# Second-layer expert gathers spread over the steps without them, with longer rings for picks and weights

## The edit

The first 544 second-layer gathers (17 blocks of 32, those of tiles 0, 1, sample, 2 and 3) were issued at steps 40 to 583, one in each step. They are now issued at steps 40 + v * 800 // 544, so 0.68 per step up to step 839. The later 256 keep their steps. The ring of transposed picks grows from 3 to 8 blocks, the ring of transposed weights from 2 to 6, since a block waits longer. The spreading of weights, the matmuls, the loads of `x1` and the ends of tiles follow the gathers' new steps. For room, two small buffers now share space: `g_o` is loaded directly in place of `subln`, and one of the two `picksT` lies in `dist`.

```diff
-def by_row(step):
-    return not PASSED[0] <= step < PASSED[1]
...
+def row_step(v):
+    return v if v < PASSED[0] else v + PASSED[1] - PASSED[0]
+
+def v_step(v):
+    return V_LAG + (v * PASSED[1] // PASSED[0] if v < PASSED[0] else row_step(v))
+
+V_AT = {v_step(v): v for v in range(V_SLOTS)}
+IDX_RING, W_RING = 8, 6
...
 def tile_end(at):
-    return FIRST[at + 1] * TOPK - 1 + V_LAG
+    return v_step(v_of(FIRST[at + 1] * TOPK) - 1)
...
-        self.idxT = [keep(f"G_idxT{i}", [P, BLOCK], I32) for i in range(3)]
+        self.idxT = [keep(f"G_idxT{i}", [P, BLOCK], I32) for i in range(IDX_RING)]
...
-        self.wT = [keep(f"G_wT{i}", [P, BLOCK]) for i in range(2)]
+        self.wT = [keep(f"G_wT{i}", [P, BLOCK]) for i in range(W_RING)]
...
-        self.picksT = [sb(ctx, f"T_picksT{i}", [P, 3, P]) for i in range(n)]
+        self.picksT = [sb(ctx, "T_picksT", [P, 3, P]), self.dist[:, 3 * P:6 * P].rearrange("p (j k) -> p j k", k=P)]
...
-            if k >= V_LAG and by_row(k - V_LAG):
-                self.gather_v(pool, v_of(k - V_LAG))
+            if k in V_AT:
+                self.gather_v(pool, V_AT[k])
...
-            if b >= 2:
-                dve.wait_ge(self.z_made, b - 1)
+            if b >= W_RING:
+                dve.wait_ge(self.z_made, b - W_RING + 1)
             dve.drain()
-            dve.transpose(self.wT[b % 2][:, :], self.weights[b % 2][:, :]).then_inc(self.w_turned, 1)
+            dve.transpose(self.wT[b % W_RING][:, :], self.weights[b % 2][:, :]).then_inc(self.w_turned, 1)
...
-        x1_at = {TOPK * FIRST[at] + 58: at for at in range(TILES) if at not in STREAMED}
+        spread_at = {v_step(BLOCK * b + 3) - 8: b for b in range(V_SLOTS // BLOCK)}
+        x1_at = {v_step(v_of(TOPK * FIRST[at])) + 18: at for at in range(TILES) if at not in STREAMED}
...
-            if c == 2 and n % 2 == 0 and 2 <= n <= GROUPS_ALL and by_row(TOPK * (n - 2)):
-                self.spread(act, n - 2)
+            if k in spread_at:
+                self.spread(act, spread_at[k])
...
-            v = k - V_LAG
-            if v >= 0 and v % 4 == 3 and v < U_SLOTS and by_row(v):
-                self.weigh_rows(pe, v)
+            if k in V_AT and V_AT[k] % 4 == 3:
+                self.weigh_rows(pe, V_AT[k] // 4)
```

More of the change, by code:

```diff
@@ L227 @@
 V_SLOTS = U_SLOTS - (PASSED[1] - PASSED[0])
-def by_row(step):
-    return not PASSED[0] <= step < PASSED[1]
 def v_of(step):
     return step - max(0, min(step, PASSED[1]) - PASSED[0])
+def row_step(v):
[3 more added lines that the diff above has]
+V_AT = {v_step(v): v for v in range(V_SLOTS)}
+assert len(V_AT) == V_SLOTS
+IDX_RING, W_RING = 8, 6
 class Ring:
@@ L290, in memory @@
         self.g_o, self.neg_lam = keep("g_o", [P, VD]), keep("neg_lam", [P, 1])
-        self.lam_sum, self.lam_exp, self.subln = keep("lam_sum", [P, 2]), keep("lam_exp", [P, 2]), keep("subln", [P, VD])
+        self.lam_sum, self.lam_exp = keep("lam_sum", [P, 2]), keep("lam_exp", [P, 2])
         self.A, self.C, self.D, self.E, self.F = [], [], [], [], []
@@ L744, in gather_v @@
         j = QUADS * (m % 4) + m // 4
-        self.gather(pool, self.v_rows[ring.slot[v]], self.a["peer_v"], self.idxT[b % 3][:, j:j + 1], self.v_in[ring.slot[v]])
+        self.gather(pool, self.v_rows[ring.slot[v]], self.a["peer_v"], self.idxT[b % IDX_RING][:, j:j + 1], self.v_in[ring.slot[v]])
     def chunk_masks(self, pool):
@@ L802, in inputs_sp @@
                 eng.dma_start(self.lam_in[:, k, :], a[name].to_broadcast([P, DDH])).then_inc(self.later_in, 16)
-            eng.dma_start(self.subln[:, :], a["diff_subln"].to_broadcast([P, VD])).then_inc(self.later_in, 16)
+            eng.dma_start(self.g_o[:, :], a["diff_subln"].to_broadcast([P, VD])).then_inc(self.later_in, 16)
             eng.dma_start(self.b_gate[:, :, :], a["b_gate"].rearrange("p (b e) -> p b e", e=DC)).then_inc(self.later_in, 16)
@@ L1150, in constants_dve @@
         dve.drain().then_inc(self.lam_summed, 1)
-        dve.tensor_scalar(self.g_o[:, :], self.subln[:, :], 1.0 - LAM_INIT, None, ALU.mult)
+        dve.tensor_scalar(self.g_o[:, :], self.g_o[:, :], 1.0 - LAM_INIT, None, ALU.mult)
         dve.wait_ge(self.act_made, 1)
@@ L2081, in rank @@
                 dve.drain()
-                dve.transpose(self.idxT[v_of(TOPK * m) // BLOCK % 3][:, :], self.idx[m // 2 % 2][:, :]).then_inc(self.idx_turned, 1)
+                dve.transpose(self.idxT[v_of(TOPK * m) // BLOCK % IDX_RING][:, :], self.idx[m // 2 % 2][:, :]).then_inc(self.idx_turned, 1)
     def gate(self, dve, m):
@@ L2147, in finish_sum @@
         x1 = self.x1
-        dve.wait_ge(self.weighed, v_of(tile_end(t) + 1 - V_LAG) // 4)
+        dve.wait_ge(self.weighed, v_of(TOPK * FIRST[t + 1]) // 4)
         dve.wait_ge(self.x1_in, PIECES[t + 1])
@@ L2216, in gate_exp, with spread @@
         act.activation(self.egate[:, :], self.best[:, :], ACT.Exp, bias=self.nbest[:, 0:1], accum_out=self.esum[:, 0:1]).then_inc(self.gate_exped, 1)
-    def spread(self, act, n):
-        b = v_of(TOPK * n) // BLOCK
-        z, first = self.zw[b % 2], 4 if GROUP[n][1] == SAMPLE else 0
+    def spread(self, act, b):
+        z, first = self.zw[b % 2], 4 if GROUP[row_step(BLOCK * b) // TOPK][1] == SAMPLE else 0
         act.wait_ge(self.w_turned, b + 1)
@@ L2226, in spread @@
             act.wait_ge(self.weighed, QUADS * (b - 1))
-        src = self.wT[b % 2][:, :].rearrange("p (g i) -> p g i", i=QUADS)
+        src = self.wT[b % W_RING][:, :].rearrange("p (g i) -> p g i", i=QUADS)
         for q in range(4):
@@ L2281, in experts_pe, with weigh_rows @@
             yield
-    def weigh_rows(self, pe, step):
-        at, quad = GROUP[step // TOPK][0], v_of(step) // 4
+    def weigh_rows(self, pe, quad):
+        at = GROUP[row_step(4 * quad) // TOPK][0]
         b, i = divmod(quad, QUADS)
-        first, last_of = step == TOPK * FIRST[at] + 3, step == TOPK * FIRST[at + 1] - 1
+        first, last_of = 4 * quad == v_of(TOPK * FIRST[at]), 4 * quad + 4 == v_of(TOPK * FIRST[at + 1])
         if i == 0:
```

## The program it belongs to

```python
def _peer(h, wq, subkeys, u, v):             # 8 heads, 16 picks each, 16,384 experts of 1,024 numbers
    q = (t @ wq).reshape(-1, 8, 2, 128)
    sc = einsum("thjd,hjnd->thjn", q, subkeys)
    s1, i1 = top_k(sc[:, :, 0], 16); s2, i2 = top_k(sc[:, :, 1], 16)
    best, sel = top_k(s1[..., :, None] + s2[..., None, :], 16)
    idx = ...                                 # i1 * 128 + i2 of the selected
    g = softmax(best)
    ue, ve = u[idx], v[idx]                   # first layer, second layer
    a = gelu(einsum("thkd,td->thk", ue, t))
    return einsum("thk,thkd->td", g * a, ve)
x = x + _peer(rmsnorm(x), ...)
```

## The kernel as it stood

| what | value |
|---|---|
| median of 3 runs | 4042.79 us (4038.18 to 4051.02) |
| profiled execution, its time | 4051.47 us |
| its span | 4049.7 us |
| busy PE, DVE, ACT, POOL | 3174.0, 2501.0, 912.7, 2166.8 us |
| gathers of first and second layer | 1,056 and 800 |
| DMA moved, mean | 1306.97 MB, 323 GB/s |

### One profiled run, no edit

How to read it: one execution, slowest core, us unless ns; L and a number is a source line. 1 busy time by engine, 2 the same in 40 slices (tenths; PEclk the granted TensorE clock), 3 DMA queues, 4 the chain that set the end, 5 groups by cost and what they waited for, 6 DMA issues and landing times.

```text
span 4049.7 us, 41007 instructions
## 1 busy us (share of the span) xinstructions
PE 3174.0 (78%) x13101; PEld 1804.1 (45%) x13101; DVE 2501.0 (62%) x6368; ACT 912.7 (23%) x1918; POOL 2166.8 (54%) x1892
## 2 busy tenths in 40 slices
PE   8989987867789974669787888986534799888994
PEld 5667564533445431234544444543323533463330
DVE  2134346567866545656488886766999855695542
ACT  1235212234421110112144442211111200121000
POOL 1000024657766647756577776434655566666664
PEclk9989988977879987779877788997755699868996
DMA  6443487999999989989999999977976799989998
GB/s 220 124 139 104 138 281 260 387 352 396 381 350 409 368 333 371 395 326 378 365 379 373 376 394 400 324 238 259 340 260 217 244 406 420 411 278 365 420 420 312
DMA packets 520902, 1306.97 MB, mean 323 GB/s; under 512 B 47120, under 2 KB 243280, under 8 KB 520688
## 3 DMA queue, kind: packets, MB, share of 16 engines
q0 software_dynamic: 267264, 973.20, 63.4%
q1 hardware_dynamic: 213024, 289.45, 20.4%
q10 hardware_dynamic: 40400, 41.70, 3.1%
HBM read 1252.15 MB, written 52.02 MB: 322 GB/s over the span
## 4 chain that ended last, share of the span: by engine, by line
PE 41%; DVE 22%; DMA 17%; DVEq 6%; POOL 5%; issue 5%; ACT 3%; SPq 1%; ACTq 0%; POOLq 0%
DVE G_u_rows L2125 7%; PE scores L889 7%; DMA G_v_rows<-in_peer_v,G_idxT 7%; PE scores L1773 6%; PE y_sum L2298 5%; PE scores L2395 4%; PE scores L1777 4%; DMA T_chunks<-in_peer_v 4%; PE scores L1862 3%; PE scores L1555 3%; POOL G_u_rows L765 2%; POOL G_v_rows L765 2%; PE scores L1967 2%; DMA scratch_dkT<-A_dkT 2%; PE scores L1462 2%
## 5 line engine op out<-in xcount | busy, mean ns | idle before, releaser
L765 POOL DMA_INDIRECT G_u_rows<-in_peer_u,G_idx x1056 | 1266.9, 1200 | 948.9 <-DVE G_dots L2125 519.4
L2125 DVE CUSTOM_DVE_ANT_0 G_u_rows<-G_u_rows,G_h 128x1024 f32<-128x1024 f32 x1056 | 1268.6, 1219 | 359.0 <-DMA G_u_rows<-in_peer_u,G_idx 334.4
L765 POOL DMA_INDIRECT G_v_rows<-in_peer_v,G_idxT x800 | 885.2, 1106 | 511.8 <-PE y_sum L2298 286.6
L2298 PE MATMUL y_sum<-G_v_rows,G_zw 128*32 128x512 f32 x3200 | 493.3, 745 | 171.2 <-DMA G_v_rows<-in_peer_v,G_idxT 156.0
L2395 PE MATMUL scores<-T_chunks,T_spread_w 128*128 128x512 f32 x1024 | 467.2, 610 | 26.7 <-DMA T_chunks<-in_peer_v 24.0
L2395 PEld LDWEIGHTS scores<-T_chunks,T_spread_w 128*128 128x128 f32 x1024 | 192.8, 194 | 302.0 <-issue 245.1
L2298 PEld LDWEIGHTS y_sum<-G_v_rows,G_zw 128*32 128x32 f32 x3200 | 100.1, 126 | 442.4 <-issue 437.8
L889 PE MATMUL scores<-A_w_in,A_hT 128*128 128x256 f32 (+2 forms) x864 | 220.7, 415 | 23.6 <-DMA A_w_in<-in_w_in 16.1
L722 POOL MEMSET G_zw<- 128x1024 f32 x2 | 1.9, 964 | 397.9 <-SPq L684 397.9
L889 PEld LDWEIGHTS scores<-A_w_in,A_hT 128*128 128x128 f32 x864 | 168.0, 197 | 75.0 <-DMA A_w_in<-in_w_in 17.5
L1773 PE MATMUL scores<-D_hT,D_w_gate 128*128 128x384 f32 x512 | 172.0, 489 | 0.0
(11 more groups left out here) (314 smaller groups left out, 4650.3 us busy)
## 6 DMA issues: line engine op xcount, KB each, us to landing
T_chunks<-in_peer_v SPq DMA_DIRECT2D x64, 1024.0 KB, 9.1
A_w_in<-in_w_in SPq DMA_DIRECT2D x24, 1024.0 KB, 13.3
D_w_gate<-in_w_gate SPq DMA_DIRECT2D x24, 1024.0 KB, 11.2
G_u_rows<-in_peer_u,G_idx POOLq DMA_INDIRECT x1056, 7.9
G_v_rows<-in_peer_v,G_idxT POOLq DMA_INDIRECT x800, 8.9
DF_w<-in_w_gate SPq DMA_DIRECT2D x12, 1024.0 KB
DF_w<-in_peer_wq SPq DMA_DIRECT2D x12, 1024.0 KB, 8.5
F_w_q<-in_peer_wq SPq DMA_DIRECT2D x12, 1024.0 KB, 6.3
```

What stands on the lines that cost most here:

```text
L765: pool.indirect_dma_start(out=buf[:, :], out_offset=None, in_=table, in_offset=bass.IndirectOffsetOnAxis(ap=rows, axis=0)).then_inc(signal ...
L2125: dve.tensor_tensor_reduce(out=self.u_rows[slot][:, :], in0=self.u_rows[slot][:, :], in1=self.h2[t % 2][:, :], scale=1.0, scalar=0.0, op0= ...
L2298: last = pe.matmul(self.ps_y[32 * c:32 * (c + 1), cols], self.zw[b % 2][:, lo:lo + 32], self.v_rows[self.ring_v.slot[4 * quad + c]][:, col ...
```

## Measured

The kernel now needs 0.75% more time.

The changed kernel takes 4075.06 us (median of 10 runs, 4069.43 to 4085.54) against 4044.05 us (10 runs, 4038.10 to 4053.36): ratio 1.0075, 95% interval 1.0064 to 1.0087. It is slower by 31 us. The profiled execution took 4083.72 us, with a span of 4081.9 us, and that of the kernel before 4051.47 us: both lie 7 to 9 us above their medians.

What follows compares the result with a forecast made beforehand. Transfers were taken to bound the steps from 800 to 2550 us. 150 us saved there less 90 us lost later gave about 60 to 70 us, hence 3975 us, range 3895 to 4045.

Steps and rivals of the forecast that it cites:

- a DMA share of 1.0 means that transfers set the step: Between 800 and 2550 us: steps take what transfers take, with DMA engines at 0.99 to 1.02 and 369 to 387 GB/s.
- 60% of the 245 us: Before 2550 us: 174 moved gathers at 1.4 us are about 245 us of transfers, of which 150 us saved.
- from 3.4 towards 3.0: Steps before 2550 us: 3.4 us each; DVE, 152 of 200 us in attention, stops them falling much below 3.0 us.
- 90 us lost behind step 584: Steps 584 to 840, about 2550 to 3210 us: the added gathers cost 90 us together, with nothing after step 840 changed.
- 25, 65 and 0 us: Losses at 2600-2800 us (matmuls on a full PE), 2800-3000 us (98 MB need about 265 us), 3000-3200 us (gathers fit).
- The way in which it would end slower: Before 2550 us dense chains, not transfers, set the steps: some 40 us back against 90 lost, 4095 us; chance slower 0.12.

Runs made afterwards that it cites:

- a kernel with the old steps: Changed kernel with second-layer gathers back at their old steps, longer rings and shared buffers kept: 4044.26 us against 4045.95 us for the kernel before, ratio 1.000.

## Afterwards

### Why the prediction was wrong

**Main cause.** 3975 us and a faster kernel were forecast, 4075 us came out. The change slowed the kernel by 31 us because the stretch that the gathers left was held up by other engines and gave back only 65 us, while the stretch that they went to lost 90 us, mostly to GpSimd, which had no time left to issue them. In the steps where the scores are made it was busy or between two gathers for 191 of 200 us, and with the early second-layer gathers left out of the changed kernel these steps went back to the 151 us that they took before the change. Moving full gathers cost 31 us, moving gathers of a quarter of the bytes 44 us (3983.28 to 4027.01), and moving the matmuls on their rows, with the early gathers left out of both kernels, 3 us (3910.05 to 3912.69): so the loss as a whole is one of gathers and not of their bytes or matmuls.

**What was foreseen: a DMA share of 1.0 means that transfers set the step.** Wrong, and this step failed the forecast. It rested on the DMA engines being at 0.99 to 1.02 of their time up to step 584, and counted 60% of the 245 us that the 174 moved gathers take there, 150 us, as saved. With the early second-layer gathers left out altogether, 534 of them, the steps before 584 fell by only 143 us; the change took 174 from those steps and won 65. Of these, some 15 come with the moved matmuls alone (1719 to 1704 us with no early gathers) and 47 are won even with a quarter of the bytes (1797 to 1750), so the other three quarters of the bytes are worth some 18 us, an estimate that takes the parts to add up.

In attention PE and DVE do 380 us of work each in 150 steps, in a chain of matmul, maximum, exponential and transposition. These steps take 487 us with a DMA share of 1.00, 476 us with a quarter of the bytes and a share of 0.81, and 470 us with no early second-layer gathers and a share of 0.68: 3.1 us a step at the least, where the forecast had them fall from 3.4 towards 3.0. The changed kernel took 495 us with 0.91, but there the matmuls have other places too, which alone costs some 11 us. The DMA engines were full and ended only a small part of the waits, some 60 of 487 us of the chain: gathers run ahead as far as their slots allow, and fill whatever time the chain takes.

In the merge, output and score steps (200 to 358) the gathers did cost: 582 us with them and 493 us without the early second-layer ones, 19 of the 89 us went with three quarters of the bytes, the others with the gathers themselves, of which GpSimd's issuing is the likely main part.

**What was foreseen: 90 us lost behind step 584.** The size was right, 90 us (653 to 743), and that was in part luck: 25, 65 and 0 us were forecast for three stretches, and 24, 49 and 17 us came out. The mechanism was half right. Some 25 us were put down to matmuls beside a full TensorE; with the early gathers left out 20 us of loss remain, nearly all in the merge and output steps. The other 65 us were put down to bytes that do not fit under 371 GB/s. That was wrong: with a quarter of the bytes for each gather the stretch took 737 us. It takes GpSimd 1.2 us to issue a gather and 0.3 us to get to the next. In the score steps the kernel before needed 2.0 us a step; 1.68 gathers a step at 1.5 us need 2.5 us. With none of the early gathers to issue these steps went back from 200 to 151 us, and the next 99, where VectorE builds the dense weights, from 273 to 257. What was missed is a division: GpSimd's busy time and its number of gathers were in the rows (129.11 us for 101 from 2800 to 3000 us), and was not set against the 1.68 gathers of a step. That is 1.28 us each, so 2.15 us for 1.68, even without the 0.30 us between two, where a step took 1.98 us.

The Trainium skill, "DMA: Bandwidth & Descriptors", section "SWDGE vs HWDGE vs iDMA", says that for DMAs issued from GpSimd a core of that engine computes the descriptors in software. The traces agree so far as they go, for they show GpSimd busy and not with what: in the changed kernel a second-layer gather keeps it busy for 1144 ns on average, and for 1154 ns where two thirds of them carry a quarter of the bytes.

**The way in which it would end slower.** The text named it: if dense chains set the steps before 2550 us, some 40 us would come back against 90 lost, 4095 us. That is what happened in the main, with 65 us for the 40. It was given a chance of 0.12, although DVE's and PE's 150 of 200 us in attention were in the rows of the profile before. Engines that feed one another, PE and DVE busy 79% of steps 400 to 550, were the limit there. This is read from their waits and from what was left without the gathers; no run made that chain shorter.

**What the accounting by steps was worth.** Taking fifty gathers from the steps where their issuing costs (200 to 358) and putting them into every second step of the stretch that VectorE sets (740 to 838) made the kernel faster than before, 0.9953 (0.9936 to 0.9969). Late gathers as such cost nearly nothing there. Spreading them evenly put 0.68 gathers into each step of the merge, output and score stages too, where TensorE and then GpSimd had no room.

**Open.** The 8 us lost behind step 835, half of which a kernel with the old steps shows as well, and how the places of the matmuls on the rows make attention longer: some 11 us in steps 400 to 550 with no early gathers in either kernel, and 11 us in steps 358 to 584 when only fifty gathers were moved. The no-gather and quarter-bytes runs are single executions; their main readings are of 40 us and more, or of stretches that agree between several kernels within some us; the shares of 15 to 20 us are less sure.

### What to carry to other kernels

A queue that runs ahead into free slots looks full whatever sets the pace; before counting on its bandwidth, ask what its issuer waits for once it is lighter, or take the transfers out and look. For gathers, count the issuer's time in each stretch (number of gathers times issue time and gap) beside the bytes: an engine at 53% of the span can be at 100% where work is moved to. Compare kernels by steps of the work and not by windows of time, and spread work by each stretch's free room, not evenly.

### What the runs showed of the hardware that was not expected

An indirect DMA of 128 rows costs GpSimd nearly the same for 4 KB and for 1 KB a row, 1144 and 1154 ns on average. Single ones take 0.94 to 1.99 us (one took 3.98 us), with 0.30 us at least between two. Its time on the DMA engines falls less than its bytes: 0.68 us for a quarter of what took 1.38 us (1.38 less the 0.70 us above). In steps 400 to 550, 150 gathers fewer and a DMA share of 0.68 in place of 1.00 left the busy time of PE and DVE as it was, 377 and 380 us against 384 and 383.
